# A decoder layer in fp32 pieces: the order of ScalarE's and VectorE's work in the first feed-forward round and the first token group

## What was changed

In the first round (`p is None`) ScalarE makes the two starting values of the convolution (`conv_head`) between its roundings of the up weights instead of behind them, and copies the first block product of the up half (`keep_first`) ahead of the two SiLUs instead of behind them. VectorE takes its taps of the convolution between its splits of the up weights. In the later rounds of the first group (`tight`) VectorE's two splits of the activations and two of the down weights, of which three stood ahead of the first combination and one behind it, stand one by one between the combinations.

```diff
@@ ScalarE, step(r)
             round_b(r, 1, 1)
+            if p is None:
+                conv_head(r, 0)
             round_b(r, 1, 2)
+            if p is None:
+                conv_head(r, 1)
             round_b(r, 1, 3)
             if p is None:
-                conv_head(r, 0)
-                conv_head(r, 1)
+                keep_first(r, 1, 0)
             silu_of(r, 0)
             silu_of(r, 1)
-            keep_first(r, 1, 0)
+            if p is not None:
+                keep_first(r, 1, 0)
             round_b(nxt, 0, 0)
@@ VectorE, step(r)
+            tight = G.sample and p is not None
             if p is not None:
                 split_act(p, 0)
-                if not turned:
+                if not turned and not tight:
                     split_d(p, 0)
-                split_act(p, 1)
+                if not tight:
+                    split_act(p, 1)
             combine(r, 0, 0)
             if turned:
                 split_a(G, S1)
+            elif tight:
+                split_d(p, 0)
             elif p is not None:
                 split_d(p, 1)
             combine(r, 0, 1)
             if turned:
                 split_a(G, A22)
+            elif tight:
+                split_act(p, 1)
             combine(r, 0, 2)
+            if tight:
+                split_d(p, 1)
...
             if p is None:
                 split_b(r, 1, 1)
+                tap(r, 0)
                 split_b(r, 1, 2)
+                tap(r, 1)
                 split_b(r, 1, 3)
-                tap(r, 0)
-                tap(r, 1)
```

## The program it belongs to

```python
x = x + jnp.concatenate([o_att, o_ml], axis=-1) @ w_out
h2 = rms_norm(x, norm_ffn_w)
g, u = jnp.split(h2 @ w_ffn_in, 2, axis=-1)            # 1024 -> 2 x 2816
gp = jnp.concatenate([conv_buf.astype(g.dtype), g], axis=1)
gc = conv_b + gp[:, 0:T] * conv_w[0] + gp[:, 1:T + 1] * conv_w[1] + gp[:, 2:T + 2] * conv_w[2]
x = x + (jax.nn.silu(gc) * u) @ w_down                  # 2816 -> 1024
```

## Where the time went without the edit

| what | before |
|---|---|
| time, median of 3 (us) | 2339.13 (2336.47 to 2339.35) |
| the profiled execution's own time (us) | 2336.4 |
| its span (us) | 2334.7 |
| PE / DVE / ACT / POOL busy share | 98% / 66% / 36% / 39% |
| granted TensorE clock, whole span | 0.995 |
| granted clock, 883 to 925 us | 0.92 |
| PE busy, 883 to 925 us (the first round) | 34.38 of 42.00 us |
| PE busy, 961 to 998 us (a later round of the first group) | 36.29 of 37.00 us |

### One profiled run, no edit

The page is one execution under the profiler, slowest core; times in us unless marked ns, Lnnn a source line. Parts: engine busy times, 40 slices in busy tenths (PEclk is TensorE's granted clock), DMA queues, the critical chain, the costliest instruction groups (busy, mean ns, idle before and its releaser), DMA issues.

```text
span 2334.7 us, 34616 instructions
## 1 busy us (share of the span) xinstructions
PE 2278.3 (98%) x13687; PEld 2017.1 (86%) x13687; DVE 1544.9 (66%) x2404; ACT 851.0 (36%) x1457; POOL 920.8 (39%) x724
## 2 busy tenths in 40 slices
PE   7999999999999998999999999999999999999999
PEld 6889878887777888888898899999998999999997
DVE  5666655666573446777777867666768776667665
ACT  4555622222232334333344433333334333332331
POOL 4333312222120446464544454344435343444351
PEclk9999999999999999999999999999999999999999
DMA  7433222222064555222223622221125422221221
GB/s 276 163 128 109 93 85 84 78 82 73 29 202 135 186 180 197 74 91 91 73 91 100 238 73 73 73 73 58 69 73 167 163 73 73 73 73 55 73 73 73
DMA packets 152955, 247.43 MB, mean 106 GB/s; under 512 B 18523, under 2 KB 114551, under 8 KB 150727
## 3 DMA queue, kind: packets, MB, share of 16 engines
q1 hardware_dynamic: 152763, 245.16, 30.9%
q0 software_dynamic: 32, 0.07, 0.0%
HBM read 189.28 MB, written 56.87 MB: 105 GB/s over the span
## 4 chain that ended last, share of the span: by engine, by line
PE 73%; DVE 5%; POOL 3%; DMA 2%; issue 2%; ACT 0%; SPq 0%; POOLq 0%; DVEq 0%; ACTq 0%
PE bank L114 12%; PE bank L115 12%; PE bank L116 12%; PE bank L2685 11%; PE bank L2686 11%; PE bank L2687 11%; DMA late_b_raw<-in_w_ffn_in_dram 2%; DVE late_t L3005 1%; DVE late_a_lo L2957 1%; DVE late_acc L3019 1%; POOL late_t_raw L3169 1%; PE bank L1626 1%; PE bank L2628 1%; PE bank L1630 1%; DVE late_gp L2993 1%
## 5 line engine op out<-in xcount | busy, mean ns | idle before, releaser
L2993 DVE TENSOR_TENSOR late_gp<-bank,late_gp 128x384 f32<-128x384 f32 (+1 forms) x330 | 172.3, 522 | 328.6 <-PE bank L2687 327.3
L2685 PE MATMUL bank<-late_a_hi,late_b_hi 128*128 128x384 f32 (+1 forms) x1056 | 342.9, 325 | 6.4 <-ACT late_gp L2826 5.9
L2686 PE MATMUL bank<-late_a_lo,late_b_hi 128*128 128x384 f32 (+1 forms) x1056 | 341.8, 324 | 0.0
L2687 PE MATMUL bank<-late_a_hi,late_b_lo 128*128 128x384 f32 (+1 forms) x1056 | 340.7, 323 | 0.0
L3183 POOL TENSOR_TENSOR late_t<-late_t,late_gp 128x768 f32<-128x768 f32 (+1 forms) x66 | 132.1, 2019 | 513.6 <-DVE late_gp L2993 513.6
L114 PE MATMUL bank<-late_d_hi,late_act_hi 128*128 128x512 f32 (+1 forms) x724 | 283.6, 392 | 7.0 <-DVE late_acc L3019 5.3
L115 PE MATMUL bank<-late_d_lo,late_act_hi 128*128 128x512 f32 (+1 forms) x724 | 282.1, 390 | 0.0
L116 PE MATMUL bank<-late_d_hi,late_act_lo 128*128 128x512 f32 (+1 forms) x724 | 282.0, 390 | 0.0
L2685 PE MATMUL bank<-late_a_hi,late_t_hi 128*128 128x384 f32 (+1 forms) x792 | 259.7, 328 | 11.5 <-DVE late_gp L2993 8.9
L3019 DVE TENSOR_TENSOR late_acc<-bank,late_acc 128x512 f32<-128x512 f32 (+1 forms) x374 | 242.7, 681 | 34.3 <-PE bank L116 33.9
L2686 PE MATMUL bank<-late_a_lo,late_t_hi 128*128 128x384 f32 (+1 forms) x792 | 256.2, 323 | 0.0
(11 more groups left out here) (358 smaller groups left out, 5023.3 us busy)
## 6 DMA issues: line engine op xcount, KB each, us to landing
late_b_raw<-in_w_ffn_in_dram SPq DMA_DIRECT2D x66, 1024.0 KB, 5.1
late_d_raw<-in_w_down_dram SPq DMA_DIRECT2D x32, 1024.0 KB, 4.9
att_next_hh<-h_parts SPq DMA_DIRECT2D x16, 1024.0 KB, 4.8
late_a_raw<-h_parts SPq DMA_DIRECT2D x14, 768.0 KB, 5.2
att_x<-in_x_prompt_dram SPq DMA_DIRECT2D x16, 512.0 KB, 5.0
h_parts<-att_h_hi SPq DMA_DIRECT2D x16, 512.0 KB, 3.0
h_parts<-att_h_lo SPq DMA_DIRECT2D x16, 512.0 KB, 4.4
late_x<-in_x_prompt_dram SPq DMA_DIRECT2D x16, 512.0 KB, 3.6
```

Source lines behind the costliest of these rows:

```text
L2685: nc.tensor.matmul(out, w_h, hi[:, c, :], start=first, stop=False, skip_group_check=True)
L2686: nc.tensor.matmul(out, w_h, lo[:, c, :], start=False, stop=False, skip_group_check=True)
L2687: ins_ = nc.tensor.matmul(out, w_l, hi[:, c, :], start=False, stop=last, skip_group_check=True)
L2993: nc.vector.tensor_tensor(dst, bk, src, ALU.add).then_inc(c_dve, 1)
```

## Forecast, written ahead of the run

TensorE was taken to bound the kernel, with only its idle stretches to win: 2339.1 - 1 (first round) + 0 (later rounds), a little less for rounds with slack, gives 2338 us, 8 times in 10 between 2331.5 and 2343.5.

## Timing with the edit

The kernel now needs 1.7% more time.

The changed kernel took 2378.81 us (median of 5 runs, 2377.19 to 2382.63) beside 2339.35 us (median of 5) for the kernel before: a ratio of 1.0172 (95% interval 1.0160 to 1.0184), 39 us slower. The profiled execution has a span of 2377.1 us, against 2334.7.

A forecast was written before the change was run, and what follows sets the result against it.

The forecast's parts named there:

- The first round: First round: of TensorE's 5.7 us wait for ScalarE's copy about 1 us, at most 1.5, is won; the rest moves later.
- the lowered clock: First round: the lowered clock behind the old wait cost nothing more, or comes back behind the new one.
- the earlier combination buys nothing while the ring's chain doesn't shorten: Later rounds: about 0.6 us freed in each of ten, but the up weights' chain to the ring of banks doesn't shorten.
- 0 per round, between -0.5 and +0.6: Later rounds of the first group: net effect on time per round, put at 0, between -0.5 and +0.6 us.
- The gain at the gate half: Later rounds: the combination comes earlier and frees about 0.6 us in each of ten rounds.
- The way to slower: Longer ring chain in ten rounds plus lower first-round clock: 2345 us; chance of slower by over 0.2%: 0.15.
- the splits that meet GpSimd's sums of the up weights: Later rounds: two splits now meet these sums, and the ring's chain grows by 0.6 us in each of ten rounds.
- a lower clock behind a new wait in the first round: First round, part of the way to slower: a new wait of 4 us lowers the clock again.

## Afterwards

### Why the prediction was wrong

The forecast was 2338 us, no change; measured were 2378.81 us beside 2339.35, 1.7% slower (1.0160 to 1.0184).

**The main cause.** A round computes its gate half, then the down projection of the round before, then its up half. In the first token group's ten later rounds TensorE ends the gate half 1.07 us earlier, because VectorE's first combination no longer stands behind three splits. The next gate weights' load, which is issued at that point, comes earlier with it, and GpSimd's four sums of those weights now begin while VectorE still has three or more operations of its convolution taps to do, in nine of the ten rounds; before, it had one or none left. The two engines then take turns: with GpSimd beside them tap operations of 0.28 and 0.75 us took 1.3 and 1.8. In one such round, read closely, VectorE's additions into the ring come 2.3 us later against the round. The down projection needs the banks that they free, and waits for them 37.8 us in all, some 3.8 us a round, where it waited 4.0 us in all before. With the spread of VectorE's splits over those rounds as the only change, the kernel took 2379.55 us, the whole loss. With GpSimd's gate sums held back until the taps were done, and all else as changed, it took 2335.02 us beside 2338.44 for the kernel before, ratio 0.9985, and the waits were 7.7 us.

**The ledger of the ten rounds.** The waits for the ring grew by 33.8 us; 6.3 us of waits for combinations went, 1.4 for a split of down weights, and 1.7 that the profile puts down to nothing. Of the 42.4 us between the two profiled spans that leaves 18.0. They are mostly the clock: with the same number of instructions TensorE was busy for 16.5 us more over the whole kernel (2294.8 against 2278.3). After a wait of 3.81 us it issued its next matmuls at half pace, 1.2 GHz instead of 2.4, and the granted clock of the 6 us behind it was 0.72, that is 1.7 us of full clock lost. Six of the ten rounds lost that much, three lost twice that (0.66 over the 10 us from 1188 us, 3.4 us), and the one with a wait of 1.66 us lost nothing: 20 us together, some of them while TensorE was still waiting (0.50 from 1062.3 to 1063.9 us). The windows view of the changed kernel ahead of and behind the wait of 3.81 us (start and end, length, busy time of TensorE, its weight loads, VectorE, ScalarE and GpSimd, granted clock, DMA share, GB/s):

```profile
1210.00:1228.40 18.40, 18.40 (x119) 16.89 (x117) 14.52 (x19) 7.86 (x11) 13.06 (x13) 1.00 0.35 115
1232.20:1238.20 6.00, 5.97 (x19) 4.72 (x20) 4.88 (x7) 0.09 (x1) 0.64 (x1) 0.72 0.00 0
```

**The first round: the mechanism was right.** The prediction said that of the 5.7 us wait for ScalarE's copy about 1 us would be won, since a combination behind a split of the next gate weights waits for GpSimd's sums, whose data lands at a fixed time. The sums began 19.1 us behind the issue of the up weights' load before and after, the long wait became two of 2.16 and 2.56 us, the combination came 0.65 us earlier against its round, and the lowered clock stayed (0.92 from 883 to 925 us, before and after). The round itself got no shorter in the trace of the changed kernel (32.65 us against 32.56 from that issue to the end of the up half). Alone, this part measured 1.0003 (0.9993 to 1.0013), which can't tell a gain of 1 us from none.

**That the earlier combination buys nothing while the ring's chain doesn't shorten: borne out as far as it went.** With the sums held off the taps, the waits for combinations were 1.5 us instead of 6.6 and those for the ring 7.7 instead of 4.0: most of what the one gave, the other took. The whole change and the hold together were worth 0.15% (0.05 to 0.25%); their shares were not measured apart.

**The step that failed: "0 per round, between -0.5 and +0.6".** It took the chain from the up weights' load over the sums and the taps to the ring as fixed, apart from the splits that move under the up weights' sums. Those splits lengthened two of the sums, to 1.7 and 2.2 us, but spared the first one, and the fourth sum ended only 0.2 us later. The second meeting of GpSimd and VectorE, gate sums against taps, was not looked at. It doesn't stay in place when TensorE's gate half ends earlier, and the kernel before had a margin of less than half a microsecond in its narrowest rounds: its sums began 3.8 to 4.4 us behind the first tap operation, and from 3.4 us down a second operation is delayed, from 3.1 us down a third. The measured price was about 4 us per round, not 0.6. The gain at the gate half, which it put at 0.6 us, was 1.07, and that widened the shift.

**The way to slower: a like collision at another place, and a seventh of the size.** It named the splits that meet GpSimd's sums of the up weights, and a lower clock behind a new wait in the first round, and came to 2345 us. The hold on the gate sums left those up weights' sums as long as they were (1.69 and 2.17 us) and the loss went, so they were not the cause. The clock that cost time fell in the later rounds.

**What the two engines meet in.** The Trainium skill, page "SBUF — State Buffer", section "SBUF: two separate sides", says that VectorE and GpSimd share a pair of ports under an exclusive lock, held for a whole instruction, and that a VectorE operation with two SBUF inputs needs it against a GpSimd operation that reads SBUF. The trace agrees: tap operations and splits, with two inputs in SBUF, are lengthened beside GpSimd's sums by up to 1.1 us, less than one such sum (1.3 us), and combinations beside the same sums, whose one input is a PSUM bank, stay at 0.45 us. The same skill's page "TensorE: Matmul & The Clock Gate", section "What's actually happening", says that the lower clock is the default and that activity releases it; the trace agrees as far as it goes: from 925 to 1345 us matmuls went at half pace only behind waits, and came back to full pace while TensorE worked (0.43 us from one 512-column matmul to the next behind the wait of 3.81 us, which ended at 1232.2 us, and 0.23 again from 1236.4 us on).

### What to carry to other kernels

Where an engine is relieved of a small wait, its next load is issued earlier, and everything that this load starts moves against the rest of the round: write down which pairs of operations on VectorE and GpSimd stand next to each other in time, and how wide the gap is, before calling an earlier finish harmless. A run of many short operations on the chain suffers most beside the other engine's long ones, since each of them can wait for nearly a whole one (here 1.0 to 1.1 us each). If such a phase is only luck, pin it: here a wait of GpSimd for the end of the taps took away a loss of 1.7%.

### What the runs showed of the hardware that was not expected

- A VectorE operation's wait beside GpSimd doesn't scale with its size: one of 64 elements went from 0.28 to 1.28 us and more, one of 512 from 0.75 to 1.77.
- The effect goes in steps, not on a slope: by how long after the first tap operation the sums began, one operation more or less was delayed, and the wait for the ring was 0.2 to 0.9 us with one (1.7 in one round), 1.8 to 2.4 with two, 3.7 to 3.8 with three, 4.6 to 4.8 with four.
- In the changed kernel TensorE's granted clock was 1.00 from 961 to 998 us, where its wait was 1.66 us, and fell to half behind waits of 3.4 to 4.6 us, which cost 1.7 or 3.4 us of full clock more. The length of a wait does not settle it: with the spread of the splits alone, a wait of 2.42 us left the clock at 1.00 (1018 to 1030 us), and one of 2.41 us had 0.76 behind it (1229 to 1236 us).
